# Decode attention by column tiles of TensorE, and the output weight pieces split inside the head loop

**Trace summary.** The page is one execution under the profiler, slowest core; times in us unless marked ns, Lnnn a source line. Parts: engine busy times, 40 slices in busy tenths (PEclk is TensorE's granted clock), DMA queues, the critical chain, the costliest instruction groups (busy, mean ns, idle before and its releaser), DMA issues.

```text
span 388.9 us, 8347 instructions; the slowest of 8 cores (386.1 to 388.9 us)
## 1 busy us (share of the span) xinstructions
PE 335.0 (86%) x3325; PEld 227.8 (59%) x3325; DVE 285.8 (73%) x460; ACT 247.0 (64%) x419; POOL 113.6 (29%) x119
## 2 busy tenths in 40 slices
PE   0658994999999999996988798879679999999993
PEld 0226852334434444446442525669669999999993
DVE  1599853557889558888898776676459999979752
ACT  2996223634786468886387775665368888878640
POOL 0002764001667652212336710000243232330000
PEclk9978998899999999997899989999669999999996
DMA  7998799200223021012652516904448999999901
GB/s 173 309 265 277 215 305 266 91 0 2 79 99 109 7 69 54 7 49 90 212 159 75 211 55 196 328 21 156 173 162 272 299 343 341 335 301 311 346 10 56
DMA packets 22590, 66.35 MB, mean 171 GB/s; under 512 B 4264, under 2 KB 6248, under 8 KB 22296
## 3 DMA queue, kind: packets, MB, share of 16 engines
q1 hardware_dynamic: 20904, 64.54, 51.7%
q10 hardware_dynamic: 1456, 0.70, 0.6%
q0 software_dynamic: 192, 0.59, 0.6%
HBM read 64.52 MB, written 1.30 MB: 169 GB/s over the span
## 4 chain that ended last, share of the span: by engine, by line
PE 33%; DVE 23%; issue 18%; ACT 13%; POOL 7%; DMA 3%; SPq 0%; ACTq 0%; POOLq 0%; DVEq 0%
PE PS L611 9%; PE PS L612 9%; PE PS L613 9%; DVE sb_wl L1263 6%; DVE rd L1322 4%; ACT sb_wh L995 3%; POOL ring L525 3%; DMA rx<-xT 3%; PE PS L826 2%; ACT rd L1087 2%; DVE rn L1411 2%; POOL rn L602 1%; DVE rd L1384 1%; DVE rk L421 1%; POOL rk L531 1%
## 5 line engine op out<-in xcount | busy, mean ns | idle before, releaser
L611 PE MATMUL PS<-rn,sb_wh 128*128 128x132 f16 (+2 forms) x744 | 148.1, 242 | 26.5 <-DVE sb_wl L1263 18.5
L612 PE MATMUL PS<-rn,sb_wh 128*128 128x132 f16 (+2 forms) x744 | 148.2, 241 | 0.0
L613 PE MATMUL PS<-rn,sb_wl 128*128 128x132 f16 (+2 forms) x744 | 147.6, 241 | 0.0
L611 PEld LDWEIGHTS PS<-rn,sb_wh 128*128 128x128 f16 x744 | 73.4, 100 | 40.9 <-issue 23.5
L1263 DVE SCALAR_TENSOR_TENSOR sb_wl<-sb_raw,sb_wh 128x1024 f16<-128x1024 f32 x58 | 70.7, 1244 | 17.1 <-ACT sb_wh L995 16.9
L612 PEld LDWEIGHTS PS<-rn,sb_wh 128*128 128x128 f16 x744 | 73.6, 100 | 12.4 <-issue 4.9
L613 PEld LDWEIGHTS PS<-rn,sb_wl 128*128 128x128 f16 x744 | 73.6, 100 | 10.7 <-issue 2.2
L995 ACT ACTIVATE sb_wh<-sb_raw 128x1024 f16<-128x1024 f32 x58 | 59.0, 1046 | 13.9 <-DMA sb_raw<-w 10.0
L1263 DVE SCALAR_TENSOR_TENSOR sb_wl<-rx,sb_wh 128x1024 f16<-128x1024 f32 x41 | 48.9, 1229 | 1.5 <-ACT sb_wh L995 1.5
L1087 ACT ACTIVATE rd<-rs,sb_small 4x1056 f16<-4x1056 f32 x31 | 36.2, 1168 | 18.1 <-DVE sb_small L1330 18.1
L1322 DVE TENSOR_SCALAR_CACHE_REDUCE rd<-rs,sb_small 128x1024 f16<-128x1024 f32 (+1 forms) x33 | 42.1, 1276 | 6.4 <-ACT rs L1136 5.9
(11 more groups left out here) (227 smaller groups left out, 560.1 us busy)
## 6 DMA issues: line engine op xcount, KB each, us to landing
sb_raw<-w SPq DMA_DIRECT2D x58, 512.0 KB, 7.0
rx<-w SPq DMA_DIRECT2D x41, 512.0 KB, 10.3
rx<-xT SPq DMA_DIRECT2D x4, 512.0 KB, 9.1
rx<-xT SPq DMA_DIRECT2D x2, 1024.0 KB, 15.0
rx<-cache_kT SPq DMA_DIRECT2D x1, 2048.0 KB, 12.2
rx<-cache_v SPq DMA_DIRECT2D x1, 2048.0 KB, 18.3
rr<-rope SPq DMA_DIRECT2D x2, 530.0 KB, 9.4
rd<-xT SPq DMA_DIRECT2D x1, 528.0 KB, 6.7
```

The source lines that it names most:

```text
L611: pe.matmul(out, wht, xht, start=first, stop=False, **kw)
L612: pe.matmul(out, wht, xlt, start=False, stop=False, **kw)
L613: return pe.matmul(out, wlt, xht, start=False, stop=last, **kw)
```

**Starting point.**

| | before |
|---|---|
| time, median of 3 runs | 392.74 us |
| the profiled execution: time | 390.8 us |
| its span, slowest of the 8 cores (386.1 to 388.9 us) | 388.9 us |
| mean granted TensorE clock, per core | 0.938 to 0.957 |
| busy: TensorE, VectorE, ScalarE, GpSimd | 335.0, 285.8, 247.0, 113.6 us |
| one high part of a piece (line 995, ScalarE), mean | 1046 ns |
| one low part of a piece (line 1263, VectorE), mean | 1244 ns |

**Task.**

```python
def _sparse_attention(q, qi, wi, pos_q, k, v, ki, pos_k, topk):
    rel = jax.nn.relu(jnp.einsum('bthd,bsd->bths', qi, ki))
    score = jnp.einsum('bths,bth->bts', rel, wi) * idx_scale
    score = jnp.where(allowed[None], score, -jnp.inf)
    top_val, top_idx = lax.top_k(score, topk)            # 256 keys per query
    logits = jnp.einsum('bthd,btkhd->bthk', q, k[top_idx]) * (HEAD_DIM ** -0.5)
    p = jax.nn.softmax(logits, axis=-1)
    return jnp.einsum('bthk,btkhd->bthd', p, v[top_idx])

def _layer(x, pos, past, ...):
    xn = _rms_norm(x, g_attn)
    q, k, v, qi, ki, wi, u, vs = _mixer_inputs(xn, w_in, pos)
    attn = _sparse_attention(...)                        # 8 heads x 64
    sgu, vn = _sgu(u, vs, ln_g, ln_b, w_s, b_s)          # gate, 4 groups x 128
    h = x + jnp.concatenate([attn, sgu], axis=-1) @ w_out
    hn = _rms_norm(h, g_ffn)
    return h + (jax.nn.silu(hn @ w_gate) * (hn @ w_up)) @ w_down, ...
```

**Patch.** Decode Q.K writes the four pairs of heads to four separate sets of 32 PSUM partitions, one matmul each, instead of accumulating four matmuls on one set of 32 rows whose query columns are zero outside their pair. So logits, mask, exponential and probabilities of decode have 128 partitions instead of 32 (8 of each 32 rows are used), the mask is spread to 128 rows, and P is turned in nine 128 x 128 blocks; the ninth lies in the bank that the gate's sum is read from, and waits for that. Decode P.V becomes four matmuls of 128 columns per block, each on its 32 partitions, instead of one of 512 columns; its result is copied out as 128 x 128 and turned in one transpose instead of four. Of the five pieces split ahead of the loop only piece 27 stays there; 28 and 29 are split at the end of heads 1 and 4, and 30 and 31 at the end of head 7.

```diff
             14: [13], 16: [14], 18: [15], 22: [16], 23: [17, 18], 24: [19, 20], 25: [21, 22], 26: [23], 27: [24], 28: [25, 26]}
-HEAD_PIECES = [27, 28, 29, 30, 31]
+HEAD_PIECES = {-1: [27], 1: [28], 4: [29], 7: [30, 31]}
...
                                 pe.wait_ge(peaked, 1)
-                            last = pe.matmul(bank(6)[:, g * OWN_D:(g + 1) * OWN_D], vn[1][0:DEC, cs],
+                            last = pe.matmul(bank(6)[:, P + g * OWN_D:P + (g + 1) * OWN_D], vn[1][0:DEC, cs],
                                              wsTd[0:DEC, g, :], start=True, stop=True)
...
                         key = Kc[:, i, c0:c0 + w] if c0 < SEQ else kd[:, i, :]
-                        last = pe.matmul(bank(4 + c0 // 512)[0:ROWS_D, 0:w], Qd4[:, i, :], key, start=(i == 0),
-                                         stop=(i == PAIRS - 1))
+                        last = pe.matmul(bank(4 + c0 // 512)[32 * i:32 * (i + 1), 0:w], Qd4[:, i, :], key, start=True,
+                                         stop=True, skip_group_check=True)
                 last.then_inc(qk_done, 1)
...
                 for b in range(9):
-                    last = pe.transpose(bank(4)[:, b * ROWS_D:(b + 1) * ROWS_D], LPd[0:ROWS_D, b * P:(b + 1) * P],
-                                        ident[0:ROWS_D, 0:ROWS_D])
+                    if b == 8:
+
+                        pe.wait_ge(gate_sum, 2)
+                    last = pe.transpose(PSf[:, 2048 + b * P:2048 + (b + 1) * P], LPd[:, b * P:(b + 1) * P], ident[:, :])
                 last.then_inc(turned, 1)
...
                 pe.wait_ge(pt_hi, 1)
-                for b in range(8):
-                    pe.matmul(bank(5)[0:ROWS_D, :], PTd[:, b, :], Vc[:, b, :], start=(b == 0), stop=False)
-                pe.matmul(bank(5)[0:ROWS_D, :], PTd[0:DEC, 8, :], vd32[0:DEC, :], start=False,
-                          stop=True).then_inc(d_pv_done, 1)
+                for b in range(9):
+                    for i in range(PAIRS):
+                        rows, cs = slice(32 * i, 32 * (i + 1)), slice(P * i, P * (i + 1))
+                        p, v = (PTd[:, b, rows], Vc[:, b, cs]) if b < 8 else (PTd[0:DEC, 8, rows], vd32[0:DEC, cs])
+                        last = pe.matmul(bank(5)[rows, 0:P], p, v, start=(b == 0), stop=(b == 8),
+                                         skip_group_check=True)
+                last.then_inc(d_pv_done, 1)
...
                 pe.wait_ge(d_pv_evac, 1)
-                for i in range(PAIRS):
-                    last = pe.transpose(bank(5)[:, i * ROWS_D:(i + 1) * ROWS_D], od32[0:ROWS_D, i * P:(i + 1) * P],
-                                        ident[0:ROWS_D, 0:ROWS_D])
-                last.then_inc(turned, 1)
+                pe.transpose(bank(5)[:, 0:P], od32[:, :], ident[:, :]).then_inc(turned, 1)
...
                     act.wait_ge(mask_spread, 1)
-                    act.activation(mask32[0:ROWS_D, :], PSf[0:ROWS_D, 2048:2048 + SD], ACT.Copy).then_inc(mask32_ready, 1)
+                    act.activation(mask32, PSf[:, 2048:2048 + SD], ACT.Copy).then_inc(mask32_ready, 1)
                     gate_normal(0)
...
                 act.wait_ge(peaked, j + 1)
-                x = LPd[0:ROWS_D, 0:SD] if j == 0 else LP[(j - 1) % 3]
-                R = ROWS_D if j == 0 else P
-                act.activation(x, x, ACT.Exp, scale=-1.0, bias=nmx[0:R, j:j + 1],
-                               accum_out=rsum[0:R, j:j + 1]).then_inc(exp_done, 1)
+                x = LPd[:, 0:SD] if j == 0 else LP[(j - 1) % 3]
+                act.activation(x, x, ACT.Exp, scale=-1.0, bias=nmx[:, j:j + 1],
+                               accum_out=rsum[:, j:j + 1]).then_inc(exp_done, 1)
...
                 if g == 0:
-                    act.activation(PTd.rearrange("p b r -> p (b r)"), bank(4)[:, 0:9 * ROWS_D], ACT.Copy).then_inc(pt_hi, 1)
+                    act.activation(PTd.rearrange("p b r -> p (b r)"), PSf[:, 2048:2048 + 9 * P], ACT.Copy).then_inc(pt_hi, 1)
                     return
                 if g == 1:
-                    o = bank(5)[:, 0:PAIRS * 40].rearrange("p (i c) -> p i c", i=PAIRS)
+                    o = bank(5)[:, 0:P].rearrange("p (i c) -> p i c", i=PAIRS)
                     for e in range(2):
...
             exp(2)
-            for p in HEAD_PIECES:
+            for p in HEAD_PIECES[-1]:
                 w_high(p)
             act.wait_ge(d_pv_done, 1)
-            act.activation(od32[0:ROWS_D], bank(5)[0:ROWS_D, :], ACT.Copy).then_inc(d_pv_evac, 1)
+            act.activation(od32, bank(5)[:, 0:P], ACT.Copy).then_inc(d_pv_evac, 1)
             group_high(1)
...
                     head_outputs(0)
+                for p in HEAD_PIECES.get(h, []):
+                    w_high(p)
             for p in range(P_FF - 1, P_FF + 2):
...
                 if j == 0:
-                    args = dict(out=LPd[0:ROWS_D, 0:SD], in0=PSf[0:ROWS_D, 2048:2048 + SD], in1=mask32[0:ROWS_D, :],
-                                accum_out=nmx[0:ROWS_D, 0:1])
+                    args = dict(out=LPd[:, 0:SD], in0=PSf[:, 2048:2048 + SD], in1=mask32, accum_out=nmx[:, 0:1])
                 else:
...
                               ALU.add).then_inc(gate_sum, 1)
-            dve.tensor_tensor(mix32[:, :, P:OWN], bank(6)[:, 0:GROUPS * OWN_D].rearrange("p (g t) -> p g t", g=GROUPS),
+            dve.tensor_tensor(mix32[:, :, P:OWN], bank(6)[:, P:P + GROUPS * OWN_D].rearrange("p (g t) -> p g t", g=GROUPS),
                               bsb[:, :, P:OWN], ALU.add).then_inc(gate_sum, 1)
...
             peak(2)
-            for p in HEAD_PIECES:
+            for p in HEAD_PIECES[-1]:
                 w_low(p)
...
                     head_outputs(0)
+                for p in HEAD_PIECES.get(h, [])[0:1]:
+                    w_low(p)
+            scale_outputs(1)
+            for p in HEAD_PIECES[7][1:]:
+                w_low(p)
             w_low(P_FF - 1)
-            scale_outputs(1)
             w_low(P_FF)
```

More of the change, by code:

```diff
@@ L187, in hybrid_step @@
         PTl = [rn(21120 + 2048 * i + 1024, [512], F16) for i in range(4)]
-        PTd = rn(29312, [9, ROWS_D])
+        PTd = rn(29312, [9, P])
         rk = region("rk", 16384)
@@ L223, in hybrid_step @@
         vd32 = sb("vd32", [512])
-        od32, o32 = ring(0, [512]), rb[0]
+        od32, o32 = ring(0, [P]), rb[0]
         ru = region("ru", 2 * GROUPS * OWN * 4)
@@ L232, in hybrid_step @@
         per_feature = sb("per_feature", [1])
-        Qid, Qdf = sb("Qid", [ROWS_D]), sb("Qdf", [PAIRS * 40])
-        Qd4 = Qdf[:, 0:PAIRS * ROWS_D].rearrange("p (i r) -> p i r", i=PAIRS)
+        Qid, Qd4 = sb("Qid", [ROWS_D]), sb("Qd4", [PAIRS, 32])
         g3 = sb("g3", [3, KT])
-        pick, spread = sb("pick", [OWN_D]), sb("spread", [ROWS_D])
+        pick, spread = sb("pick", [OWN_D]), sb("spread", [P])
         bits, bitf = sb("bits", [33], U32), sb("bitf", [32])
@@ L538, in _ @@
             pool.tensor_tensor(xcol[:, 4:10], xcol[:, 4:10], mhalf[:, 4:10], ALU.pow).then_inc(rstd_ready, 1)
-            for v in (Qh[:, :, :], Ql[:, :, :], Qid[:, :], Qdf[:, :]):
+            for v in (Qh[:, :, :], Ql[:, :, :], Qid[:, :], Qd4[:, :, :]):
                 pool.memset(v, 0.0).then_inc(filled, 1)
@@ L595, in _ @@
             pool.wait_ge(main_done, NU)
-            pool.memset(LPd[0:ROWS_D, SD:9 * P], 0.0).then_inc(lp_tail, 1)
+            pool.memset(LPd[:, SD:9 * P], 0.0).then_inc(lp_tail, 1)
             pool.wait_ge(gate_hi, 1)
@@ L765, in spread_mask @@
                     w = min(512, SD - c0)
-                    last = pe.matmul(bank(4 + c0 // 512)[0:ROWS_D, 0:w], spread[0:OWN_D, :], scd[0:OWN_D, c0:c0 + w],
+                    last = pe.matmul(bank(4 + c0 // 512)[:, 0:w], spread[0:OWN_D, :], scd[0:OWN_D, c0:c0 + w],
                                      start=True, stop=True)
@@ L1299, in query_low @@
                     d = Qid[:, :].rearrange("p (h t) -> p h t", h=HEADS)[rows, hs, :] if name == "qi" else \
-                        Qdf[:, :].rearrange("p (i c) -> p i c", i=PAIRS)[rows, 2 * i:2 * i + 2, place]
+                        Qd4[rows, 2 * i:2 * i + 2, place]
                     dve.tensor_copy(d, res[rows, :, P:OWN]).then_inc(qd_ready, 1)
@@ L1414, in invert @@
             def invert(j):
-                R = ROWS_D if j == 0 else P
                 dve.wait_ge(exp_done, j + 1)
-                dve.reciprocal(rinv[0:R, j:j + 1], rsum[0:R, j:j + 1]).then_inc(inverted, 1)
+                dve.reciprocal(rinv[:, j:j + 1], rsum[:, j:j + 1]).then_inc(inverted, 1)
             def normalise_decode():
@@ L1421, in normalise_decode @@
                 dve.wait_ge(inverted, 1)
-                x = LPd[0:ROWS_D, 0:SD]
-                dve.tensor_scalar(x, x, rinv[0:ROWS_D, 0:1], WS, ALU.mult, ALU.mult).then_inc(d_p_ready, 1)
+                x = LPd[:, 0:SD]
+                dve.tensor_scalar(x, x, rinv[:, 0:1], WS, ALU.mult, ALU.mult).then_inc(d_p_ready, 1)
             def group_low(g):
@@ L1688, in position_tables @@
```

(2 more changed lines are left out.)

**Forecast.** TensorE was taken to carry the path into the head loop, where VectorE and ScalarE wait for each other. Stage terms summed to -0.5 us; with 2 us for half clock, the forecast was 394.2 us, range 390.6 to 397.2.

**Effect.** The kernel now needs 4.5% more time.

| | before | after |
|---|---|---|
| time, median | 392.39 us, 4 executions (391.98 to 392.78) | 410.0 us, 4 executions (408.9 to 423.0) |
| ratio of the medians, 95% interval | | 1.0449 [1.0417, 1.0481] |
| the profiled execution: time | 390.8 us | 409.51 us |
| its spans, cores 0 to 7 | 386.1 to 388.9 us | 404.2 to 407.6 us |
| mean granted TensorE clock, per core | 0.938 to 0.957 | 0.863 to 0.881 |

The kernel became 4.5% slower: by its medians 17.6 us. Two of the four executions are left out of the ratio, because one die (a group of four cores) ran over 1% longer than the other at a lower clock: at 423.0 us cores 6 and 7 stood at a mean clock of 0.819, and at 408.9 us cores 0 and 1 stood at 0.933 and 0.918 while the others stood at 0.86 to 0.88.

A forecast was written before the change was run, and what follows sets the result against it.

The forecast's parts named there:

- half clock in the prompt heads ahead of the loop: Prompt heads' start: after a longer TensorE wait, half clock costs up to 2.6 us on 24 matmuls; 2 us taken.
- P.V on column tiles: Decode P.V: 72 passes overlap only partly, leaving 37 steps, 5.1 us for 9.75, so -4.7 us.
- The copy of the result and one transpose for four: Behind decode P.V: the result's copy and one transpose instead of four give -0.5 us.
- Copies and transposes ahead of P.V: Ahead of decode P.V: full-block turning of P, ninth block's wait for the gate sum, and wider copy cost +1.4 us.
- Q.K faster but off the path: Decode Q.K: gains 2.5 to 3 us, but prompt heads wait for the split and gate chain on VectorE and ScalarE.
- Two pieces in the loop: Head loop, heads 1 and 4: each split piece delays its head about +1.7 us, +3.3 together.
- The two pieces at the end of head 7 find slack: End of the head loop: the pieces split at head 7 find slack; no cost was added for them.
- The prediction's other side: Whole kernel: four tiles overlap fully, P.V takes about 2.6 us, clock stays up, 389.7 us; faster overall had chance 0.32.

The follow-up runs named there:

- column tiles alone: Changed kernel with all five output weight pieces split ahead of the head loop again; ratio to the kernel before 1.004 on the first chip, 1.0053 later.
- moved pieces alone: Kernel before with only the pieces moved, decode attention unchanged; ratio 1.0136 on the first chip, later executions of 395.01, 395.70, 412.08 and 412.59 us.
- waits filled: Changed kernel with extra unread fp32 matmuls in TensorE's waits; 401.31 us on the first chip (ratio to before 0.9946), later 388.32 us (0.991).

**Why the prediction was wrong.**

The prediction said 394.2 us, with a range of 390.6 to 397.2 and slower as the likelier side. Measured were 410.0 us beside 392.4. The direction was right and the size was not.

**The main cause.** In the measured executions the chip granted TensorE a third clock level, 0.812 of full speed, on all eight cores: it set in 4 to 8 us into the output projection, gave way to half clock in the norm behind it, and then held for 105.8 us, almost to the end of the feed-forward part. The kernel before had 92.2 us of full clock there. It is bound by TensorE, so the time follows the clock: 595 matmuls in 40 us for 696. The number that shows its worth is the same kernel without it: in a later comparison the unaltered changed kernel ran at 1.00 through its feed-forward part and took 394.21 us beside 391.86. So 15 to 16 of the 17.6 us go with the level (410.0 - 394.2 = 15.8; from the matmul counts, 105.8 x (1 - 595/696) = 15.4), and about 2.4 us with the change's own stages. The change leaves the feed-forward part's matmuls as they were.

**The step that failed.** The prediction gave the clock one term, half clock in the prompt heads ahead of the loop, at 2 us, and held everything behind the loop at the clock it had before. The possible loss of clock was looked for only where the change makes TensorE wait. That step missed a level that the profile of before does not show once, and that needs no wait: a kernel with extra matmuls in TensorE's waits stood at full clock from 219 to 262 us and still fell to 0.812 in the output projection.

**Is the level the change's doing?** Only in part shown. The changed code alone does not decide it: the unaltered changed kernel had it on all cores in two profiles taken on two occasions, and on none in a third, on the very chip where the second had been taken. Nor is the kernel before immune: on a first chip it took 403.4 us at mean clocks of 0.89 to 0.92, and on a second its executions went from 391.59 to 407.41 us. But in the same minutes on that second chip, 48 of 48 cores of the changed kernel were slow at clocks near 0.87, and 44 of 120 of the kernel before. Beside the measured result it was so too: four executions of the kernel before at 391.98 to 392.78 us, and 30 of 32 cores of the changed kernel at 403.5 us or more. That speaks for the change making the level likelier where the chip is near it, but it is not proof, because cores and executions of the same minutes share their state. What in the change would do so, and which part, is open: the parts were never run in such minutes. The column tiles alone and the moved pieces alone each had the level on the chip where the kernel before was slow as well, and neither had it, in the profiled execution, where that one was fast; there two of four executions of the moved pieces alone had two cores at a low clock, and one of seven of the kernel before. One more execution, beside the measured result, shows that time follows the clock within one execution: cores 0 and 1 of the changed kernel stood at mean clocks of 0.933 and 0.918 there and took 386.3 and 391.5 us, the other six stood at 0.86 to 0.88 and took 405 to 407.

The Trainium skill, in "TensorE: Matmul & The Clock Gate", section "Seeing it yourself", describes a peak-current limiter that takes a die to 13/16 of full clock once three of its cores run dense matmuls, and holds it while the load lasts. Its level agrees with the 0.812 of these traces. That it takes the whole die does not agree: with the waits filled, on the first chip, it stood from 59.2 to 63.9 us on cores 6 and 7 and on no other core, and in executions of the kernel before two neighbouring cores had mean clocks of 0.907 and 0.912 while the other two of the die had 0.956 and 0.944. Nor does it always hold while the load lasts: with the waits filled it ended at 369 to 372 us and dense matmuls ran on at full clock for some 20 us. And eight cores with the same dense matmuls at 1.00 for 92.2 us, in the kernel before and in the changed one, show that such a load does not always bring it.

**The other terms, held against the executions without the level:**

- *P.V on column tiles: 37 steps instead of 72, because the second pass of a tile was taken to overlap only the first of the next; 5.1 us, a gain of 4.7.* Mis-sized: 64 passes of 128 columns on the cache took 1.95 us and the 8 on the new keys 0.4, so the gain was about 7.4 us on the slowest core, whose old P.V stood partly at half clock, and 5.7 on the cores where the old P.V took 7.05 us on the cache and 1.0 on the new keys at full clock. At full clock 1.95 us for 7.05 is 3.6 times as fast: the four tiles overlap almost fully, in both passes of an fp32 matmul.
- *The copy of the result and one transpose for four, -0.5.* Right: from the end of P.V to the transposes of the next head 0.6 us for 1.0.
- *Copies and transposes ahead of P.V: +1.4.* Right: from the start of the turning of P to the start of P.V 2.48 us for 1.21, +1.3; the copy to fp32 weights took 1.13 us for 0.41.
- *Q.K faster but off the path.* Right: it took 3.64 us for 7.05, and the prompt heads started at 218.64 us for 218.98.
- *Two pieces in the loop, +1.7 each.* Right: heads 1 and 4 took 5.2 us for 3.62, +1.6 each.
- *The two pieces at the end of head 7 find slack.* Right: the output projection took 11.98 us from its start to the norm in both.
- *Half clock ahead of the loop, 2 us.* Right in kind and place: the wait grew from 2.69 to 4.95 us, and the matmuls behind it, 12 and not the 24 that the prediction counted, took 5.07 us for 2.58, +2.5. The longer wait is what brings it: with extra matmuls in that wait the stretch stood at full clock. Missing was a second one at the loop's end, which comes with the moved pieces: at 256 to 262 us the granted clock was 0.50 for 1.00. From the end of the loop's last exponential to the output projection it made 5.2 us of 3.3; one core of the same execution stayed at full clock there and took 3.3. Keeping TensorE busy in its waits won 5.9 us in all (388.32 us for 394.21).

On the slowest cores these terms add up to the 1.1 us by which the output projection started later (262.28 us for 261.15): the gain of P.V was larger than predicted, and the second half clock and the rest of the first took it back. The other 2.7 us between the two spans (392.7 and 388.9) lie in the feed-forward part, where the half clock of the norm reached 11.2 us into it for 8.8; the rest of them is not explained. These errors cancelled, and that was luck. That the sum of 394.2 agrees to 0.1 us with the 394.21 us of the comparison without the level is therefore no proof of its terms, and it is not the time that was asked for. The prediction's other side, four tiles that overlap and a clock that stays up, at 389.7 us, is what the kernel with filled waits came near, at 388.32.

**What to carry to other kernels.**

Where TensorE fills a long stretch, the granted clock of that stretch is a term of the sum with a price of its own: here 0.81 for 1.00 over some 100 us cost 15 us, over six times the 2.4 us that the edited stages cost. Before a difference of some per cent is given to an edit, compare the clock stretch by stretch on all cores, and run both kernels again at another time: the ratio of this change was 1.045 on one occasion and 1.006 on another. And a matmul stage made faster off the path is not free: here it lengthened TensorE's wait from 2.7 to 5.0 us, and the half clock that followed cost 2.5 us; filling those waits turned a loss of 2.4 us into a gain of 3.5 (388.32 for 391.86).

**What the runs showed of the hardware.**

- Four matmuls on four sets of 32 output partitions run at the same time, also in fp32 with its two passes: 64 passes of 128 columns in 1.95 us, 0.031 us each, where 16 passes of 512 columns, the same products, took 7.05 us at full clock too, 0.44 us each. Q.K's 16 passes took 3.64 us at half clock for 7.05 us at full clock. The Trainium skill, in the same page, section "Part 3: Packing small matmuls — row/col tiling", has concurrent tiles and a speedup of 2.38 for three column tiles; the trace agrees that they run at the same time, and four here gave 3.6 (7.05 us for 1.95).
- The granted clock has a third level, 0.812. Two neighbouring cores share it: with the pieces moved alone it stood in the feed-forward part for 72.1 us on cores 0 and 1, 74.9 on 2 and 3, 78.0 on 4 and 5 and 76.9 on 6 and 7, and ended before the dense matmuls did. A pair can have it while the rest of the die has not: with the waits filled cores 6 and 7 alone had it from 59.2 to 63.9 us, and by the mean clocks so had cores 0 and 1 in an execution of the kernel before: they took 401.2 and 400.7 us at 0.907 and 0.912 while cores 2 and 3 took 386.1 and 387.4 at 0.956 and 0.944.
- The same program on the same chip had that level on all cores of the traced execution at one time, and on none minutes later: 409.34 us as the median of six executions, 394.21 of four.
- Longer waits of TensorE bring half clock behind them: with the tiles alone the granted clock was 0.77 to 0.91 at 219 to 231 us, where a wait had grown from 2.69 to 4.97 us, and with the pieces alone it was 1.00 there.
